# A new order of steps in both slots of a supertile and in the last one, in a GLA and Mamba-2 decoder step

## The edit

Only the list of steps is changed; the work of each step is the same. In the core of the diff below: in the first slot `xtok` stands ahead of `sc`, the scan ahead of `la`, and `y` with `y1` ahead of `osum` and of a gate; in the second slot `mul` stands ahead of `atm`, `y` and `y1` ahead of `osum`, the second z block pair ahead of `ysum`, and `wa` and `dt` at the end. The epilogue has a written list, in which the second gate and the transposes of the last states stand ahead of the first branch product. The turns of the three banks follow the list.

```diff
 def first_slot(s):
...
-    out += nx(("softplus", n), ("dtexp", n), ("la", n), ("scan", n))
+    out += nx(("softplus", n), ("dtexp", n), ("scan", n))
...
+    out += nx(("la", n))
...
-    out += nx(("x", n, 0), ("xraw", n, 0))
-    out += [("kt", *c), ("ktok", *c)]
-    out += nx(("x", n, 1), ("xraw", n, 1), ("eb", n), ("ebl", n))
-    out += [("dec", *c, 0), ("dec", *c, 1), ("sc", *c), ("xtok", *c), ("scm", *c), ("xdt", *c)]
+    out += nx(("x", n, 0), ("x", n, 1))
+    out += [("kt", s, 0)]
+    out += nx(("xraw", n, 0))
+    out += [("ktok", s, 0)]
+    out += nx(("xraw", n, 1), ("eb", n), ("ebl", n))
+    out += [("dec", s, 0, 0), ("xtok", s, 0), ("scm", s, 0), ("dec", s, 0, 1), ("sc", s, 0), ("xdt", s, 0)]
...
-    out += [("osum", *c)]
+    out += [("y", s, 0), ("y1", s, 0)]
+    out += pv(("tanh", p, 2))
     out += nx(("conv", n, 0))
...
+    out += [("osum", s, 0)]
...
 def second_slot(s):
...
-    out += [("at", *c), ("atm", *c)]
+    out += [("at", s, 1)]
+    out += pv(("res", p, 1))
+    out += n2(("xnT", t, 0))
+    out += [("mul", s, 1), ("atm", s, 1)]
...
-    out += [("kv", *c), ("S", *c)]
+    out += [("kv", s, 1), ("S", s, 1)]
+    out += at0(("zp", "v"), ("ze", "v"))
+    out += [("y", s, 1)]
...
+    out += [("y1", s, 1)]
...
-    out += [("Sbf", *c), ("osum", *c)]
-    out += norm_b[2:3]
+    out += [("Sbf", s, 1), ("osum", s, 1)]
+    out += n2(("xnT", t, 1))
     out += nx(("g", n, 3), ("gsil", n, 3), ("conv", n, 3), ("xsil", n, 3))
-    out += [("y", *c), ("y1", *c), ("h", *c), ("yz", *c)]
-    out += norm_b[3:4]
+    out += [("h", s, 1), ("yz", s, 1)]
     out += at7(("zH", 2), ("zxb", 4))
+    out += n2(("xnTg", t, 1))
...
-    out += norm_b[4:6]
-    out += nx(("z", n, 2), ("zsil", n, 2), ("conv", n, 5), ("xsil", n, 5), ("halo", n))
...
-    out += [("ysum", *c)]
-    out += nx(("z", n, 3), ("zsil", n, 3))
-    out += norm_b[6:]
...
+    out += nx(("z", n, 2), ("zsil", n, 2), ("zsil", n, 3))
...
+    out += nx(("z", n, 3))
...
+    out += nx(("halo", n), ("xsil", n, 5))
+    out += [("ysum", s, 1)]
...
+    out += n2(("wa", t))
...
+    out += n2(("dt", t))
...
 def epilogue():
...
+    return [("yg", 7, 1), ("xres", 7), ("orms", 7, 1), ("yrms", 7, 1), ("og", 7, 1), ("gt", 7, 0), ("tanh", 7, 0), ("mrg", 7, 0), ("zH", 4), ("zxb", 6),
+            ("hT",), ("gt", 7, 1), ("ab", 7, 0), ("zH", 5), ("ab", 7, 1), ("tgm", 7, 0), ("tanh", 7, 1), ("tgm", 7, 1), ("mrg", 7, 1), ("zxb", 7),
...
```

More of the change, by code:

```diff
@@ L103, in v4 @@
     return ap.rearrange("p (h i) -> p h i", h=h)
[L106 to L112, removed]
-def prologue():
[L116 to L131, removed]
@@ L134, in last_norm @@
[L134 to L145, removed]
+def prologue():
+    return [("xsq", 0, 0), ("xn", 0, 0), ("xsq", 0, 1), ("xnTg", 0, 0), ("xn", 0, 1), ("zsq",), ("xnT", 0, 0), ("xnT", 0, 1), ("xnTg", 0, 1), ("wcast", 0),
+            ("wcast", 2), ("zxn",), ("alr", 0), ("dt", 0), ("wa", 0), ("softplus", 0), ("dtexp", 0), ("rates", 0), ("la", 0), ("scan", 0), ("x", 0, 0),
+            ("wcast", 1), ("xraw", 0, 0), ("xraw", 0, 1), ("eb", 0), ("ebl", 0), ("zxnT",), ("zxnTs",), ("k", 0, 0), ("k", 0, 1), ("ktT", 0, 0), ("x", 0, 1),
+            ("ktT", 0, 1), ("q", 0, 0), ("qtT", 0, 0), ("q", 0, 1), ("qtT", 0, 1), ("wcast", 3), ("wcast", 4), ("xn", 1, 0), ("xsq", 1, 0), ("xsq", 1, 1),
+            ("xn", 1, 1), ("xnT", 1, 0), ("xnTg", 1, 0), ("x", 0, 2), ("xraw", 0, 2), ("conv", 0, 0), ("x", 0, 3), ("xraw", 0, 3), ("conv", 0, 1),
+            ("x", 0, 4), ("xraw", 0, 4), ("conv", 0, 2), ("x", 0, 5), ("xraw", 0, 5), ("conv", 0, 3), ("xnT", 1, 1), ("xnTg", 1, 1), ("conv", 0, 4),
+            ("conv", 0, 5), ("wcast", 5), ("wcast", 6), ("gates",), ("zp", "a"), ("zp", "dt"), ("zdta",), ("zp", "qk"), ("ze", "qk"), ("wcast", 7),
+            ("wcast", 8), ("xsil", 0, 0), ("alr", 1), ("xsil", 0, 1), ("xsil", 0, 2), ("xsil", 0, 3), ("xsil", 0, 4), ("xsil", 0, 5), ("halo", 0), ("dt", 1),
+            ("wa", 1)]
@@ L148, in first_slot @@
 def first_slot(s):
-    c, n, p = (s, 0), s + 1, s - 1
-    more = n < NSC
+    p, n, t = s - 1, s + 1, s + 2
     def nx(*steps):
[L154 to L166, removed]
@@ L167, in first_slot @@
-    out += [("ccol", *c)]
-    out += nx(("softplus", n), ("dtexp", n), ("la", n), ("scan", n))
[L169 to L173, removed]
-    out += nx(("x", n, 0), ("xraw", n, 0))
-    out += [("kt", *c), ("ktok", *c)]
-    out += nx(("x", n, 1), ("xraw", n, 1), ("eb", n), ("ebl", n))
@@ L177, in first_slot @@
-    out += [("dec", *c, 0), ("dec", *c, 1), ("sc", *c), ("xtok", *c), ("scm", *c), ("xdt", *c)]
-    out += nx(("k", n, 0), ("k", n, 1), ("ktT", n, 0), ("ktT", n, 1))
-    out += [("at", *c), ("atm", *c)]
[L180 to L193, removed]
-    out += [("osum", *c)]
-    out += nx(("conv", n, 0))
-    out += merge_steps(p, 2)
-    out += at7(("zo", 0), ("zst", 0), ("zQ", 2), ("zkv", 2), ("zS", 2))
@@ L198, in first_slot @@
[L198 to L210, removed]
@@ L211, in first_slot @@
-    out += nx(("xsil", n, 1), ("conv", n, 2))
-    out += [("ysum", *c)]
[L213 to L229, removed]
+        return list(steps) if n < NSC else []
@@ L238, in at7 @@
         return list(steps) if s == NSC - 1 else []
[L240 to L245, removed]
+    out = [("cum", s, 0), ("bcu", s, 0, 0), ("bcu", s, 0, 1)]
@@ new lines, in first_slot @@
+    out += pv(("xres", p))
+    out += at7(("zld",), ("zldS", 2), ("zc",), ("zQ", 0), ("zQ", 1))
+    out += [("ccol", s, 0)]
+    out += nx(("softplus", n), ("dtexp", n), ("scan", n))
+    out += at0(("zdt",), ("zdA",), ("zalrT",))
+    out += nx(("la", n))
+    out += at0(("zalr",), ("zwa",), ("zaadd",), ("za",), ("zdAe",))
+    out += pv(("orms", p, 1), ("yrms", p, 1), ("og", p, 1), ("yg", p, 1))
+    out += [("v", s, 0), ("ecum", s, 0, 0), ("diff", s, 0, 0), ("vtok", s, 0), ("ecum", s, 0, 1), ("diff", s, 0, 1)]
@@ new lines, in first_slot @@
+    out += at0(("wcast", 9), ("wcast", 10), ("late",))
+    out += nx(("x", n, 0), ("x", n, 1))
[4 more added lines that the diff above has]
+    out += [("dec", s, 0, 0), ("xtok", s, 0), ("scm", s, 0), ("dec", s, 0, 1), ("sc", s, 0), ("xdt", s, 0)]
+    out += nx(("k", n, 0), ("k", n, 1), ("ktT", n, 0), ("ktT", n, 1))
+    out += [("at", s, 0), ("atm", s, 0)]
+    out += nx(("x", n, 2), ("xraw", n, 2), ("q", n, 0), ("q", n, 1), ("qtT", n, 0), ("qtT", n, 1))
@@ new lines, in first_slot @@
+    out += at0(("zp", "x0"), ("ze", "x0"), ("zp", "x1"), ("ze", "x1"))
+    out += [("mul", s, 0)]
+    out += at0(("g", s, 0), ("gsil", s, 0), ("g", s, 1), ("gsil", s, 1))
+    out += pv(("gt", p, 0))
+    out += [("o", s, 0)]
+    out += at0(("g", s, 2), ("gsil", s, 2), ("g", s, 3), ("gsil", s, 3))
+    out += [("osq", s, 0), ("t1", s, 0)]
+    out += at0(("zbuf",), ("zu",))
+    out += pv(("tanh", p, 0), ("ab", p, 0), ("tgm", p, 0))
+    out += at0(("zbufT",))
+    out += pv(("mrg", p, 0), ("gt", p, 1), ("tanh", p, 1))
@@ new lines, in first_slot @@
+    out += [("kv", s, 0), ("Sbf", s, 0), ("S", s, 0)]
+    out += pv(("mrg", p, 1), ("ab", p, 1), ("tgm", p, 1))
+    out += at7(("zkv", 0), ("zS", 0), ("zkv", 1), ("zS", 1))
+    out += [("y", s, 0), ("y1", s, 0)]
+    out += pv(("tanh", p, 2))
+    out += nx(("conv", n, 0))
+    out += pv(("gt", p, 2))
+    out += [("osum", s, 0)]
+    out += at7(("zo", 0), ("zst", 0), ("zS", 2))
+    out += pv(("ab", p, 2), ("tgm", p, 2), ("mrg", p, 2))
+    out += at7(("zQ", 2), ("zkv", 2))
+    out += [("h", s, 0)]
@@ new lines, in first_slot @@
+    out += at0(("z", s, 0), ("zsil", s, 0), ("z", s, 1), ("zsil", s, 1), ("z", s, 2), ("zsil", s, 2), ("z", s, 3), ("zsil", s, 3), ("zacc",))
+    out += pv(("gt", p, 3), ("tanh", p, 3), ("ab", p, 3))
+    out += [("hbf", s, 0), ("yz", s, 0)]
+    out += pv(("tgm", p, 3), ("mrg", p, 3))
+    out += at7(("zkv", 3), ("zS", 3))
+    out += [("ysq", s, 0)]
+    out += nx(("xsil", n, 0), ("conv", n, 1))
+    out += pv(("gt", p, 4), ("tanh", p, 4), ("ab", p, 4), ("tgm", p, 4), ("mrg", p, 4))
+    out += at7(("zo", 1), ("zS", 4), ("zst", 1), ("zQ", 3), ("zkv", 4))
@@ new lines, in first_slot @@
+    out += pv(("gt", p, 5), ("tanh", p, 5), ("ab", p, 5), ("tgm", p, 5), ("mrg", p, 5))
+    out += at7(("zkv", 5), ("zS", 5))
+    out += nx(("xsil", n, 1), ("conv", n, 2))
+    out += [("ysum", s, 0)]
+    out += pv(("gt", p, 6), ("tanh", p, 6), ("ab", p, 6), ("tgm", p, 6), ("mrg", p, 6))
+    out += at7(("zkv", 6), ("zS", 6))
+    out += pv(("gt", p, 7), ("tanh", p, 7), ("ab", p, 7), ("tgm", p, 7), ("mrg", p, 7))
+    out += at7(("zkv", 7), ("zS", 7))
+    out += nx(("xsil", n, 2))
+    out += at0(("zxc",), ("zxcT",), ("zxcs",))
@@ new lines, in first_slot, with second_slot, nx, n2 @@
+    out += at7(("zo", 2), ("zst", 2))
+    return out
+def second_slot(s):
+    p, n, t = s - 1, s + 1, s + 2
+    def nx(*steps):
+        return list(steps) if n < NSC else []
+    def n2(*steps):
+        return list(steps) if t < NSC else []
+    def pv(*steps):
```

(91 more changed lines are left out.)

## What the kernel has to compute

```python
hn = rmsnorm(x, norm_g)
q, k, v, g, a_lr, z, xbc, dt_raw, gate_a, gate_b = split(hn @ w_in)
# GLA branch, in chunks
log_a = log_sigmoid(a_lr @ w_a2 + b_a2) / 16
o, S_new = gla_recurrence(q / 8, k, v, log_a, S0)
o = rmsnorm(o, gla_norm_g) * silu(g)
# SSD branch
xbc_c = silu(causal_conv(xbc)); xs, B, C = split(xbc_c)
dt = softplus(dt_raw + dt_bias)
y, h_new = ssd_recurrence(xs, dt, -exp(a_log), B, C, h0)
y = rmsnorm((y + d_skip * xs) * silu(z), ssd_norm_g)
merged = sigmoid(gate_a) * (o @ w_br_gla) + sigmoid(gate_b) * (y @ w_br_ssd)
out = rmsnorm(x + merged @ w_out, final_norm_g)
```

## Where the time went without the edit

| what | value |
|---|---|
| time, median of three | 687.07 us |
| profiled execution: its time, its span | 686.46 us, 684.9 us |
| TensorE busy | 572.7 us, 84% of the span |
| VectorE busy | 434.6 us, 63% |
| ScalarE busy | 360.2 us, 53% |
| GpSimd busy | 146.1 us, 21% |
| chain that ended last, TensorE's share | 57% |

### One profiled run, no edit

One profiled execution on the slowest core, in us unless ns is written; L12 is line 12 of the kernel. 1 busy time (PEld: TensorE's weight loads), 2 busy tenths in 40 slices (PEclk: granted clock), 3 DMA queues, 4 the chain that ended last, 5 costly groups with the idle time before them and its releaser, 6 DMA issues.

```text
span 684.9 us, 14794 instructions; the slowest of 8 cores (681.8 to 684.9 us)
## 1 busy us (share of the span) xinstructions
PE 572.7 (84%) x4764; PEld 420.1 (61%) x4764; DVE 434.6 (63%) x913; ACT 360.2 (53%) x731; POOL 146.1 (21%) x229
## 2 busy tenths in 40 slices
PE   1658867989989997999899989997999789658883
PEld 1445644668667866786578658865886578237421
DVE  3374544576767677667675767586667766787232
ACT  2667355653765476547554764567355546431120
POOL 5121002412210221123012301230121122234211
PEclk9977988999999999999999999999999899958997
DMA  8997993300130013001300220005011312543001
GB/s 235 338 268 199 163 170 81 100 1 2 62 124 1 2 62 124 3 1 63 124 2 1 92 95 2 1 33 155 1 32 61 112 32 74 147 133 106 17 32 42
DMA packets 16327, 56.39 MB, mean 82 GB/s; under 512 B 4566, under 2 KB 5369, under 8 KB 13820
## 3 DMA queue, kind: packets, MB, share of 16 engines
q1 hardware_dynamic: 12332, 38.57, 18.3%
q0 software_dynamic: 3776, 16.84, 10.5%
q10 hardware_dynamic: 144, 0.04, 0.1%
HBM read 50.63 MB, written 13.35 MB: 93 GB/s over the span
## 4 chain that ended last, share of the span: by engine, by line
PE 57%; DVE 17%; issue 12%; ACT 8%; DMA 2%; POOL 2%; DVEq 1%; SPq 1%; ACTq 0%; POOLq 0%
PE pb L776 15%; PE pb L563 11%; PE pb L799 8%; PE pb L788 8%; PE pb L664 3%; PE pb L640 3%; DVE xsT L1282 2%; DMA wbrg<-w_units 2%; DVE xnT L1279 2%; ACT L992 2%; DVE cacc L1282 2%; PE pb L826 2%; PE pb L922 1%; DVE xr L1282 1%; DVE y L1282 1%
## 5 line engine op out<-in xcount | busy, mean ns | idle before, releaser
L563 PE MATMUL pb<-xnT,w_in_bf 128*128 128x256 bf16 (+1 forms) x1216 | 165.2, 290 | 27.1 <-DVE xnT L1279 11.9
L563 PEld LDWEIGHTS pb<-xnT,w_in_bf 128*128 128x128 bf16 (+1 forms) x1216 | 119.5, 103 | 60.1 <-issue 34.8
L776 PE MATMUL pb<-xnT,w_in_bf 128*128 128x256 bf16 x1024 | 126.1, 278 | 2.2 <-DVE tmp L1517 2.1
L776 PEld LDWEIGHTS pb<-xnT,w_in_bf 128*128 128x128 bf16 x1024 | 100.7, 100 | 18.4 <-issue 4.0
L1694 POOL TENSOR_TENSOR mrgT<-tg 128x256 bf16<-128x256 f32 x64 | 51.1, 798 | 187.4 <-DVE tg L1282 185.3
L992 ACT ACTIVATE th<-pb 128x512 f32<-128x512 f32 x64 | 38.0, 594 | 88.7 <-PE pb L776 88.6
L1282 DVE SCALAR_TENSOR_TENSOR tg<-th,pb 128x512 f32<-128x512 f32 x64 | 43.8, 685 | 55.0 <-PE pb L788 43.1
L799 PE MATMUL pb<-wout,mrgT 128*128 128x512 bf16 x256 | 59.6, 387 | 0.5 <-POOL mrgT L1694 0.5
L1282 DVE SCALAR_TENSOR_TENSOR xsT<-xbc_raw,par,xsT 128x256 f32<-128x256 f32 x96 | 52.4, 545 | 7.6 <-ACT xsT L992 0.5
L992 ACT ACT_TABLE_LOAD x35 | 44.9, 1283 | 10.6 <-DMA xt<-xp 6.6
L1288 DVE TENSOR_SCALAR pb<-pb,ccol 128x128 f32<-128x128 f32 x128 | 34.7, 352 | 14.7 <-ACT rs L992 14.5
(11 more groups left out here) (236 smaller groups left out, 945.5 us busy)
## 6 DMA issues: line engine op xcount, KB each, us to landing
xt<-xp SPq DMA_DIRECT2D x16, 512.0 KB, 4.0
xr<-xp SPq DMA_DIRECT2D x16, 512.0 KB, 3.7
yp<-xr POOLq DMA_DIRECT2D x16, 512.0 KB, 3.0
wout<-w_units SPq DMA_DIRECT2D x4, 1024.0 KB, 13.6
w_in_bf<-w_in POOLq DMA_DIRECT2D x4, 1024.0 KB, 23.2
w_in_bf<-w_units SPq DMA_DIRECT2D x3, 1024.0 KB, 20.9
wbrg<-w_units SPq DMA_DIRECT2D x2, 1024.0 KB, 17.8
wbrs<-w_units SPq DMA_DIRECT2D x2, 1024.0 KB, 21.1
```

The source lines that it names most:

```text
L563: ins = eng.matmul(bank[b][0:m, 0:SC], lhsT=w_cols(name, kc, c0, m), rhs=xnT[s % 3][:, kc, :], start=kc == 0, stop=kc == 7)
L776: ins = eng.matmul(bv[:, j, :], lhsT=w_cols(gate, kc, (m % 4) * 128, 128), rhs=xnT[s % 3][:, kc, :], start=kc == 0, stop=kc == 7)
```

## A guess before measuring

TensorE was taken to set the time from about 150 to 560 us. Savings of 0.9 us in each of seven supertiles, about 6 us, plus about 2 us in the epilogue gave 679.5 us, range 671 to 688.

## On the chip

The edit saved 1.8% of the run time.

The changed kernel takes 675.37 us (median of four runs) against 687.32 us before in the same comparison: a ratio of 0.9824, 95% interval 0.9805 to 0.9843.

The account below looks back on a forecast made before the run.

Parts of the forecast that it names:

- the gain of the middle: Each supertile, at the low-rank projection, score product and k block: 0.9 us of TensorE's waiting saved, times seven, about 6 us.
- its likeliest case: Whole kernel: 679.5 us from shorter TensorE waits in supertiles and epilogue, with no gain counted from the clock staying up.
- a possible extra of 0.6 us: TensorE's clock in each supertile: if shorter stops kept it up, at least 0.6 us more, not counted.
- The payback at the low-rank projection: Second slot: o product stands some 1 us behind the later mask; the low-rank projection's 2.04 us wait falls to about 1 us.
- can win only 0.17 us: VectorE, before the second transposed copy of x: putting Y earlier wins only the 0.17 us idle at Y's wait.
- the score product's wait of 0.93 us: TensorE waiting for ygT: 0.93 us gone through transposes of x, an earlier last z block and the scan before dt's product.
- 0.2 us more at the k block: TensorE at the next k block, which waited 0.53 us for ScalarE: about 0.2 us more waiting.
- About 2 us were forecast for the epilogue: First branch product and second gate, waits of 2.57 and 2.06 us: new order fills them in part, about 2 us.
- The 6 us of the middle: Seven supertiles at 0.9 us each: about 6 us saved.

## Afterwards

### Why the time was right and the reasons only in part

**The main cause.** Most of the 12 us, and all that the middle of the run gained, are made by the end of the second slot, where the last convolution block goes ahead of the final scaling on VectorE, and the last z block, with its silu, ahead of the sum of squares of Y and the last silu of x. Put alone on the kernel before, this end gives 674.16 us for 687.7 us, and five supertiles in the middle take 325.1 us for 336.9 us (core 3; 329.9 us with the whole change); taken alone out of the changed kernel, it makes that one 692.87 us. The moves inside this end, `wa` and `dt` among them, were not run one by one. ScalarE shows how it works. Its timeline on core 2 at the turn of the slots, before:

```profile
267.16 0.42 ACT L992 ACTIVATE CT<-cacc 128x256 bf16<-128x256 f32 x1 [1.47 <-DVE cacc L1282]
267.48 0.37 ACT L992 ACTIVATE zs<-pb 128x256 bf16<-128x256 f32 x1
267.86 1.28 ACT L992 ACT_TABLE_LOAD   x1
```

and with the new end alone:

```profile
260.11 0.38 ACT L993 ACTIVATE zs<-pb 128x256 bf16<-128x256 f32 x1 [0.49 <-PE pb L564]
260.42 0.42 ACT L993 ACTIVATE CT<-cacc 128x256 bf16<-128x256 f32 x1
260.85 1.28 ACT L993 ACT_TABLE_LOAD   x1
```

Before, the last silu of x waited 1.47 us for the convolution on VectorE, with the last silu of z, the table load, the softplus and the norms in line behind it; VectorE did the final scaling first:

```profile
264.13 1.28 DVE L1282 SCALAR_TENSOR_TENSOR xr<-xr,sm,fng_rep 128x1024 f32<-128x1024 f32 x1
```

The load began 1.06 us after TensorE opened the first slot (266.80 us); with the new end it begins 0.28 us ahead of it (261.13 us), so the norms, and ygT (the normalised, transposed Y) behind them, come 1.3 us earlier. In the changed kernel the load is as early (0.28 us ahead), and with the end taken out of it the silu waits 1.48 us and the load begins 1.07 us late again (core 3). The score product, which waited 0.65 to 2.06 us for ygT, then waits 0.4 us. In the supertile shown it had waited

```profile
274.39 0.34 PE L682 MATMUL pb<-CT,BT 64*128 64x128 bf16 x2 [1.92 <-DVE ygT L1279]
```

That takes 1.0 us of idle time out of a supertile (4.35 us to (325.09 - 308.41)/5 = 3.34 us), and with it the second long stop: TensorE's busy time falls by another 1.34 us (63.02 to 61.68 us) because the clock is 1.00 for 0.97. The changed kernel keeps the better clock and loses the idle time again at the mask, as told below.

**The clock, which the prediction left out of its likeliest case.** The prediction took the gain of the middle to be idle time of TensorE, 0.9 us a supertile, and named the clock only as a possible extra of 0.6 us. In the changed kernel it was the other way: the sum of the stops stayed at 4.3 us a supertile and all the net gain, 1.35 us, was clock. That the fall comes from TensorE standing still, and not from the order itself, was tried: with 16 useless matmuls put into a 2.04 us stop, the 24 matmuls behind the stop took 2.89 us for 4.47 us, and that supertile was 1.56 us shorter though more was computed; it was so on all eight cores. The 1.58 us more are about 14 of the 24 matmuls at the lower of the clock's two levels, 1.2 for 2.4 GHz (an estimate: 16 of them take 1.75 us at the full clock, 0.11 us each, and 0.11 us more at half of it). The Trainium skill (TensorE: Matmul & The Clock Gate, What's actually happening) says that "the default state is throttled, and activity releases the throttle". The added matmuls agree with it. Which set of stops loses the clock was not settled. Before, a stop of 2.04 us with a second one of 0.65 to 2.06 us behind it lost it once in each of five supertiles, on core 2 behind the first stop in two of them and behind the second in three. With one stop of 2.04 us and no second above 0.7 us it was lost in one of five on seven cores, and in two on the eighth, of one kernel (the change with the mask in front and Y late) and in none on seven of eight cores of another (the new end alone). A stop of 1.5 to 1.8 us with one of 1.06 us behind it lost it in one or two of five in one kernel (the change with the first slot's head as before) and in none of another (the change). So the length of the stops alone does not decide it.

**The payback at the low-rank projection: the step that failed.** The prediction had the o product stand about 1 us behind the mask, and that paid back at the low-rank projection, whose wait would fall from 2.04 to about 1 us. The o product stood 1.5 to 1.8 us. The wait did fall to 1.06 us, but because Y stands earlier, and nothing was paid back: with the mask alone put ahead of the products again, the stop at the o product went, the wait at the projection stayed at 1.06 us, and the time fell from 675.4 to 668.27 us; with Y late as well it was 2.04 us again. The products ahead of the mask, put alone on the kernel before, left the wait at 2.04 us and cost 12 us (699.92 us). The mistake was to hold VectorE's time fixed while TensorE waits. Its timeline after (core 2) shows two delays, one in `CsT`, the first of the products that now stand ahead of the mask, and one ahead of `tmp`, which takes up the o product:

```profile
248.54 1.47 DVE L1277 TENSOR_TENSOR CsT<-rs,CT 128x512 bf16<-128x512 f32 x1
...
253.61 0.69 DVE L1277 TENSOR_TENSOR tmp<-gs,pb 128x512 f32<-128x512 bf16 x1 [0.59 <-ACT sq L990]
```

With the mask in front CsT took 0.68 us, and the product `tmp` had no idle time before it (core 2):

```profile
245.33 0.68 DVE L1277 TENSOR_TENSOR ATm<-pb,mask_bf 128x512 bf16<-128x512 f32 x1
...
247.06 0.68 DVE L1277 TENSOR_TENSOR CsT<-rs,CT 128x512 bf16<-128x512 f32 x1
...
248.93 0.68 DVE L1277 TENSOR_TENSOR tmp<-gs,pb 128x512 f32<-128x512 bf16 x1
...
245.14 1.12 POOL L1675 TENSOR_SCALAR xn<-xt,sm 128x1024 bf16<-128x1024 f32 x1 [0.18 <-POOL sm L1667]
```

The late o product makes ScalarE's square late, and VectorE stands 0.59 us for it. CsT is 0.79 us longer while GpSimd normalises the next x (changed kernel):

```profile
248.35 1.12 POOL L1675 TENSOR_SCALAR xn<-xt,sm 128x1024 bf16<-128x1024 f32 x1 [0.18 <-POOL sm L1667]
```

CsT begins 0.19 us into that instruction. With the mask in front, the mask (0.68 us) and the copy of x (1.21 us) run beside it, each with one operand in PSUM, and neither gets longer. The Trainium skill (SBUF — State Buffer, SBUF: two separate sides) says that VectorE instructions with two SBUF inputs and GpSimd instructions that read SBUF share a port pair, held for the whole instruction. The traces agree, as far as GpSimd's rough spans allow: in the second slots of the five supertiles, on all eight cores, CsT began inside GpSimd's instruction and took 1.17 to 1.47 us (1.47 where it began 0.19 us into it, 1.19 where it began 0.46 us into it); in the first slots, with no GpSimd instruction beside it, it took 0.68 or 0.69 us. With the products ahead of the mask alone on the kernel before, GpSimd's instruction began while VectorE was at the products, and it took 1.58 us for 1.12 and the product beside it 1.26 us for 0.42. No run took GpSimd's instruction away. On average CsT was 0.62 us longer; with the 0.59 us at `tmp` that makes 1.21 us, and TensorE's idle time was 1.21 us a supertile higher than with the mask in front (4.31 us for (323.42 - 307.91)/5 = 3.10 us), the supertile 1.30 us longer ((329.93 - 323.42)/5). With the products ahead alone on the kernel before the sum is the same: 0.84 us and 0.59 us more on VectorE, 1.44 us more of idle time on TensorE (5.79 us for 4.35 us). So the payback failed by what VectorE lost.

**Y ahead of the sum of squares.** The forecast that VectorE can win only 0.17 us by it was near: with Y put back behind the sum of squares on the kernel of 668.27 us (the change with the mask in front) a supertile took 64.87 us for 64.62 where the clock stayed up, 0.25 us. What the move does is to cut the 2.04 us stop at the low-rank projection into one of 1.06 us and two of 0.26 and 0.42 us. In that kernel the clock was then at 1.00 in all five supertiles on every core; without the move it was lost in one or two of five, and the kernel took 673.54 us.

**The first slot.** The prediction counted the score product's wait of 0.93 us as gone, by the transposes of x that fill the wait, the earlier z and the earlier scan, and 0.2 us more at the k block. The 0.93 us was a small one: the wait was 1.70 to 2.06 us in three of five supertiles on the same core. The stop did go, and the k block's wait rose from 0.3 to 0.5 us to 0.7 us. But it was the end of the second slot, with z and with the convolution that the prediction did not name, and not the transposes and the scan: these, put alone on the kernel before, gave 689.21 us, with stops of 1.2 to 1.5 us at the transposes in place of the long ones at the scores.

**The ends.** About 2 us were forecast for the epilogue; the last stretch gave 3.8 us, of which 2.5 us lie between the last sum of squares and the first output projection (39.66 us to 37.20 us), and 0.7 and 0.6 us ahead of and behind these. Of the two waits that were to be filled in part, the one of 2.57 us went and the one of 2.06 us grew to 2.44 us, and one of 1.01 us came at the transposes of the last states. These 3.8 us are not the work of the second slot's end: with that end alone the last stretch took 107.0 to 108.9 us on the eight cores, as before, and with it taken out of the changed kernel 102.5 to 103.3 us. The written list of the epilogue is the likely cause, but no run had it alone. The opening of the second slot of supertile 0, 5.0 us later after, was not forecast; by the second slot of supertile 1 most of the loss was gone.

**The sum.** 8 us were forecast, 12 us came. The 6 us of the middle came out at 6.9 us over five supertiles, and that they lie so close is luck: the end of the second slot gave 11.8 us there when it was alone (336.87 to 325.09 us), by the clock and the stop at the scores, and the mask, which the prediction had taken to be free, cost 6.5 us (329.93 for 323.42 us).
